# A decoder layer: input turned and norm sums between condition items, first projection item in halves, the samples' last rows as column quarters

### Which function is being tuned?

```python
def conditioned_layer(x, c, mixer, w_ada, b_ada, norm_mix, norm_ffn, w_in, w_out,
                      peer_wq, peer_keys, peer_u, peer_v):
    sh1, sc1, g1, sh2, sc2, g2 = adaln(c, w_ada, b_ada)   # silu(c) @ w_ada + b, six parts of 2048
    h = rmsnorm(x, norm_mix) * (1.0 + sc1[:, None]) + sh1[:, None]
    mixed, states = mixer(split_projection(h @ w_in))
    x = x + g1[:, None] * (mixed @ w_out)
    h = rmsnorm(x, norm_ffn) * (1.0 + sc2[:, None]) + sh2[:, None]
    x = x + g2[:, None] * peer_ffn(h, peer_wq, peer_keys, peer_u, peer_v)
    return x, states
# at the end: y_prompt = rmsnorm(xp, final_norm), y_sample = rmsnorm(xs, final_norm)
```

### Which lines change?

In the first stage the three blocks of x are turned after the first two condition groups instead of after three; the four parts of the norm sum stand before condition items 9 to 12 instead of after item 15. The norm on VectorE is made in two halves of 8 feature blocks, the first from the first three condition groups alone. The first projection item is loaded ahead of the small gate weights, and is summed in two halves over the features; the gates come after it. In the last stage the samples' x, gate and sum stay as four column quarters on 32 partitions each, straight from PSUM; the sum of squares is folded over the quarters by a matmul with `fold`, and the result is stored by four transfers on two queues.

```diff
@@ pe_mods @@
             for g in range(4):
                 for kq in range(4):
+                    if 9 <= 4 * g + kq <= 12:
+                        pe_norm(pe, 1, 4 * g + kq - 9, hT3)
                     pe_ada(pe, 4 * g + kq)
-                if g:
+                    if (g, kq) == (3, 0):
+                        pe_ada_T(pe, 2)
+                if 1 <= g < 3:
                     pe_ada_T(pe, g - 1)
-                if g < 3:
+                if g < 2:
                     pe_x(pe, g)
-            for q in range(4):
-                pe_norm(pe, 1, q, hT3)
+                if g == 1:
+                    pe_x(pe, 2)
             pe_ada_T(pe, 3)
@@ sp_in @@
-            sp.dma_start(w3[:, :, 0:24], wk[:, :, COL_GATES:COL_GATES + 24]).then_inc(sem("wsm_in"), 16)
-            sp.dma_start(w3[:, :, 24:40], wk[:, :, COL_BA:COL_BA + 16]).then_inc(sem("wsm_in"), 16)
             for m in range(IN_ITEMS):
                 load_in(sp, m)
+                if m == 0:
+                    sp.dma_start(w3[:, :, 0:24], wk[:, :, COL_GATES:COL_GATES + 24]).then_inc(sem("wsm_in"), 16)
+                    sp.dma_start(w3[:, :, 24:40], wk[:, :, COL_BA:COL_BA + 16]).then_inc(sem("wsm_in"), 16)
@@ pe_in @@
+            slot = in_seq(0) % RING
+            pe.wait_ge(full[slot], seq_full(in_seq(0)))
+            pe.wait_ge(sem("proj_moved"), 2)
+            for half in range(2):
+                for c in range(2):
+                    for k in range(8 * half, 8 * half + 8):
+                        if c == 0:
+                            h_ready(pe, 1, k)
+                        mm = pe.matmul(bank(c)[:, 0:TC], ring[:, slot, k * 256 + c * P:k * 256 + (c + 1) * P], hT3[:, k, :],
+                                       start=k == 0, stop=k == KD - 1)
+                    if half == 1:
+                        mm.then_inc(sem("proj_sum"), 1)
             pe.wait_ge(sem("wsm_in"), 32)
             for k in range(KD):
-                h_ready(pe, 1, k)
                 mm = pe.matmul(bank(2)[0:40, 0:TC], wsm[:, k * 40:(k + 1) * 40], hT3[:, k, :], start=k == 0, stop=k == KD - 1)
             mm.then_inc(sem("gates_fm"), 1)
             for m in range(IN_ITEMS):
                 i = in_seq(m)
-                pe_item(pe, i % RING, seq_full(i), 2 * m, hT3)
+                if m:
+                    pe_item(pe, i % RING, seq_full(i), 2 * m, hT3)
@@ dve_in @@
-            dve.wait_ge(sem("mod_moved"), 4)
-            step(dve, c, dve.tensor_tensor(mod3[:, 0:32, :], mod3[:, 0:32, :], bias_ada[:, 0:32].unsqueeze(2).to_broadcast([P, 32, 9]), ALU.add))
-            dve.sem_inc(sem("proj_moved"), 2)
-            dve_norm(dve, 1, norm1T, M_SH1, M_SC1)
+            dve.sem_inc(sem("proj_moved"), 2)
+            dve.wait_ge(sem("mod_moved"), 3)
+            step(dve, c, dve.tensor_tensor(mod3[:, 0:24, :], mod3[:, 0:24, :], bias_ada[:, 0:24].unsqueeze(2).to_broadcast([P, 24, 9]), ALU.add))
+            dve_norm(dve, 0)
+            dve_ada_rows(dve, 3)
+            dve_ada_T(dve, 3)
+            dve.wait_ge(sem("mod_moved"), 4)
+            step(dve, c, dve.tensor_tensor(mod3[:, 24:32, :], mod3[:, 24:32, :], bias_ada[:, 24:32].unsqueeze(2).to_broadcast([P, 8, 9]), ALU.add))
+            dve_norm(dve, 1)
@@ dve_window, new function in place of dve_add(dve, NT) and dve_scale(dve, NT) @@
+        def dve_last(dve):
+            c = sem("dve_steps")
+            dve.wait_ge(sem("summed"), G_OF[NT, 0] + 1)
+            step(dve, c, dve.tensor_tensor(oq, bank(G_OF[NT, 0] % 2), g2q, ALU.mult))
+            step(dve, c, dve.tensor_tensor(x1q, x1q, oq, ALU.add))
+            dve.scalar_tensor_tensor(R3(oq), R3(x1q), 1.0, R3(x1q), ALU.mult, ALU.mult, accum_out=sumsq[:, NT:NT + 1]).then_inc(sem("sumsq"), 1)
+            dve.wait_ge(sem("y_root"), 3)
+            step(dve, c, dve.reciprocal(yroot[:, NT:NT + 1], yroot[:, NT:NT + 1]))
+            dve.scalar_tensor_tensor(R3(x1q), R3(x1q), yroot[:, NT:NT + 1], R3(fnq), ALU.mult, ALU.mult).then_inc(sem("y_ready"), 1)
@@ act_window @@
             whole(1, 3)
+            for q in range(4):
+                mv = act.activation(fnq[32 * q:32 * q + 32, :], fnB[32 * q:32 * q + 32, 512 * q:512 * q + 512], ACT.Copy)
+            mv.then_inc(sem("spread"), 1)
             gelu(NT)
             final_root(1)
-            whole(NT, 0)
-            final_root(NT)
+            act.wait_ge(sem("third_square"), 2)
+            act.wait_ge(sem("spread"), 9)
+            act.activation(yroot[:, NT:NT + 1], bank(3)[:, 0:1], ACT.Sqrt, bias=eps_col, scale=1.0 / D).then_inc(sem("y_root"), 1)
+            act.wait_ge(sem("y_ready"), 3)
+            for q in (1, 3):
+                act.dma_start(y_s[:, 512 * q:512 * q + 512], x1q[32 * q:32 * q + NB, :]).then_inc(sem("y_done"), 16)
@@ pe_window, at its end @@
+            pe.wait_ge(sem("sumsq"), 3)
+            for q in range(4):
+                mm = pe.matmul(bank(3)[32 * q:32 * q + 32, 0:1], fold[:, 0:32], sumsq[:, NT:NT + 1], start=True, stop=True)
+            mm.then_inc(sem("third_square"), 1)
@@ sp_results @@
-            sp.dma_start(outs["y_sample"].rearrange("b t d -> (b t) d"), x1s).then_inc(sem("y_done"), 16)
+            for q in (0, 2):
+                sp.dma_start(y_s[:, 512 * q:512 * q + 512], x1q[32 * q:32 * q + NB, :]).then_inc(sem("y_done"), 16)
```

The norm of one half, and two memsets of the quarters' buffers ahead of the samples' expert search:

```diff
+        def dve_norm(dve, half):
+            c = sem("norm_steps")
+            ks, nk = slice(8 * half, 8 * half + 8), KD // 2
+            step(dve, c, dve.scalar_tensor_tensor(scl3[:, ks, :], mod3[:, M_SC1 + 8 * half:M_SC1 + 8 * half + 8, :], 1.0,
+                                                  norm1T[:, ks].unsqueeze(2).to_broadcast([P, nk, 9]), ALU.add, ALU.mult))
+            if half == 0:
+                dve.wait_ge(sem("root"), 1)
+                step(dve, c, dve.reciprocal(rstd, rstd))
...
+            for k in range(8 * half, 8 * half + 8):
                 dve.scalar_tensor_tensor(hT3[:, k, 0:T], xT3[:, k, 0:T], scl3[:, k, 0:1], rstd[:, 0:T], ALU.mult, ALU.mult
                                          ).then_inc(sem("h_scaled"), 1)
@@ dve_samp_rest @@
+            mark(c, dve.memset(x1q, 0.0))
+            step(dve, c, dve.memset(g2q, 0.0))
             dve.memset(qp, 0.0).then_inc(sem("qp_clear"), 1)
```

More of the change, by code:

```diff
@@ L352, in dve_mods @@
         def dve_mods(dve):
-            for g in range(4):
+            for g in range(3):
                 dve_ada_rows(dve, g)
-                if g < 3:
+                if g:
+                    dve_ada_T(dve, g - 1)
+                if g < 2:
                     dve_x(dve, g)
[L357 to L361, removed]
+                if g == 1:
+                    dve_x(dve, 2)
+            dve_ada_T(dve, 2)
         full_base = [192] * RING
@@ L389, in pe_norm @@
                 mm.then_inc(sem("square_sum"), 1)
-        def dve_norm(dve, n, normT, m_shift, m_scale):
+        def dve_norm(dve, half):
             c = sem("norm_steps")
[L394 to L401, removed]
+            ks, nk = slice(8 * half, 8 * half + 8), KD // 2
[4 more added lines that the diff above has]
+                step(dve, c, dve.reciprocal(rstd, rstd))
+            hs, xs = hT3[:, ks, T:TC], xT3[:, ks, T:TC]
+            step(dve, c, dve.tensor_tensor(hs, xs, rstd[:, T:TC].unsqueeze(1).to_broadcast([P, nk, NB]), ALU.mult))
+            step(dve, c, dve.tensor_tensor(hs, hs, scl3[:, ks, 1:9], ALU.mult))
+            dve.tensor_tensor(hs, hs, mod3[:, M_SH1 + 8 * half:M_SH1 + 8 * half + 8, 1:9], ALU.add).then_inc(sem("h_sample"), 1)
+            for k in range(8 * half, 8 * half + 8):
                 dve.scalar_tensor_tensor(hT3[:, k, 0:T], xT3[:, k, 0:T], scl3[:, k, 0:1], rstd[:, 0:T], ALU.mult, ALU.mult
@@ L405, in h_ready @@
         def h_ready(pe, n, k):
-            if k == 0:
-                pe.wait_ge(sem("h_sample"), n)
+            if k % 8 == 0:
+                pe.wait_ge(sem("h_sample"), 2 * (n - 1) + k // 8 + 1)
             pe.wait_ge(sem("h_prompt"), KD * (n - 1) + k + 1)
@@ L1948, in layer_program @@
         h2w = pT[:, 0:D]
-        h2s, g2s, x1s = cvR[0:NB, :], work[0:NB, 2600:2600 + D], work[0:NB, 4700:4700 + D]
+        h2s, g2q, x1q, fnq, oq = cvR[0:NB, :], work[:, 2600:3112], work[:, 4700:5212], work[:, 5212:5724], work[:, 5724:6236]
+        quarter = lambda ap, q: R3(ap[32 * q:32 * q + NB, :])
         g2B, fnB = hT[:, 0:D], hT[:, D:2 * D]
@@ L1987, in layer_program @@
         quads += [(hT3, 1, q, h2r[1]) for q in range(4)] + [(xT3, 1, q, x1r[1]) for q in range(4)]
-        quads += [(mix_s3, None, q, R3(h2s)) for q in range(4)] + [(xT3[:, :, T:TC], None, q, R3(x1s)) for q in range(4)]
-        quads += [(mod3[:, M_G2:M_G2 + KD, 1:9], None, q, R3(g2s)) for q in range(4)]
+        quads += [(mix_s3, None, q, R3(h2s)) for q in range(4)] + [(xT3[:, :, T:TC], None, q, quarter(x1q, q)) for q in range(4)]
+        quads += [(mod3[:, M_G2:M_G2 + KD, 1:9], None, q, quarter(g2q, q)) for q in range(4)]
         def rows_T(pe, n):
@@ L2003, in rows_moved @@
```

(21 more changed lines are left out.)

### What does the profiler show before the change?

One profiled execution on the slowest core, in us unless ns is written; L12 is line 12 of the kernel. 1 busy time (PEld: TensorE's weight loads), 2 busy tenths in 40 slices (PEclk: granted clock), 3 DMA queues, 4 the chain that ended last, 5 costly groups with the idle time before them and its releaser, 6 DMA issues.

```text
span 2644.6 us, 31428 instructions
## 1 busy us (share of the span) xinstructions
PE 1838.4 (70%) x11621; PEld 1203.7 (46%) x11621; DVE 1094.2 (41%) x1939; ACT 418.3 (16%) x946; POOL 703.4 (27%) x600
## 2 busy tenths in 40 slices
PE   5799999998888952676749898674444206566573
PEld 1477777877868952575635565211111102211020
DVE  2200002416674497766670007317777870000014
ACT  0100000122262221434310110201101000000011
POOL 1000000000010015534352223345653643232234
PEclk9899999999999985877869999776666557676786
DMA  9889997435037689999999999999999999999997
GB/s 385 297 308 348 327 338 247 154 84 171 5 102 234 207 274 414 413 412 412 413 419 406 419 417 418 411 416 374 394 396 393 404 392 388 333 421 421 422 420 313
DMA packets 285366, 894.06 MB, mean 338 GB/s; under 512 B 26383, under 2 KB 160579, under 8 KB 212059
## 3 DMA queue, kind: packets, MB, share of 16 engines
q0 software_dynamic: 78384, 569.78, 53.1%
q1 hardware_dynamic: 178946, 296.39, 31.9%
q10 hardware_dynamic: 27884, 25.92, 2.9%
HBM read 883.35 MB, written 17.21 MB: 341 GB/s over the span
## 4 chain that ended last, share of the span: by engine, by line
DMA 41%; PE 34%; DVE 12%; POOL 6%; issue 4%; SPq 3%; ACT 1%; DVEq 0%; POOLq 0%; PEldq 0%; ACTq 0%
DMA sb_ring<-in_peer_u_dram,sb_dist 18%; DMA sb_ring<-in_peer_v_dram,sb_modT 18%; PE ps L419 14%; POOL sb_ring L2693 6%; DVE sb_ring L2160 5%; PE ps L2613 3%; DMA sb_ring<-in_w_ada_dram 3%; PE ps L213 3%; PE ps L1913 2%; SPq L1404 2%; PE ps L2369 1%; SPq L1403 1%; PE ps L2332 1%; PE ps L752 1%; PE ps L762 1%
## 5 line engine op out<-in xcount | busy, mean ns | idle before, releaser
L2160 DVE SCALAR_TENSOR_TENSOR sb_ring<-sb_ring,sb_pT 128x2048 f32<-128x2048 f32 x264 | 603.0, 2292 | 230.7 <-DMA sb_ring<-in_peer_u_dram,sb_dist 187.6
L2693 POOL DMA_INDIRECT sb_ring<-in_peer_u_dram,sb_dist x256 | 389.4, 1521 | 545.6 <-DVE sb_ring L2160 373.3
L2613 PE MATMUL ps<-sb_ring,sb_xT 128*32 128x512 f32 x2048 | 340.2, 760 | 186.1 <-DMA sb_ring<-in_peer_v_dram,sb_modT 182.9
L2693 POOL DMA_INDIRECT sb_ring<-in_peer_v_dram,sb_modT x256 | 254.7, 995 | 551.6 <-PE ps L2613 529.5
L419 PE MATMUL ps<-sb_hT,sb_ring 128*128 128x264 f32 x1664 | 374.8, 387 | 0.0
L419 PEld LDWEIGHTS ps<-sb_hT,sb_ring 128*128 128x128 f32 x1664 | 314.8, 190 | 66.0 <-issue 13.0
L2613 PEld LDWEIGHTS ps<-sb_ring,sb_xT 128*32 128x32 f32 x2048 | 50.0, 121 | 413.9 <-DMA sb_ring<-in_peer_v_dram,sb_modT 362.8
L2448 PE MATMUL ps<-sb_ident,sb_ring 128*128 128x128 f32 x512 | 104.4, 361 | 137.3 <-DMA sb_ring<-in_cache_cmp_kv_dram 111.3
L2448 PEld LDWEIGHTS ps<-sb_ident,sb_ring 128*128 128x128 f32 x512 | 78.5, 185 | 161.0 <-DMA sb_ring<-in_cache_cmp_kv_dram 129.5
L2502 ACT ACTIVATE sb_pT<-ps 128x256 f32<-128x256 f32 x256 | 127.3, 659 | 99.0 <-PE ps L2448 99.0
L1710 PE MATMUL ps<-sb_work,sb_pT 128*64 128x512 f32 (+1 forms) x96 | 68.4, 805 | 91.6 <-ACT sb_work L1588 89.6
(11 more groups left out here) (604 smaller groups left out, 2347.6 us busy)
## 6 DMA issues: line engine op xcount, KB each, us to landing
sb_ring<-in_w_ada_dram SPq DMA_DIRECT2D x48, 2048.0 KB, 10.9
sb_ring<-in_w_in_dram SPq DMA_DIRECT2D x26, 2048.0 KB, 14.1
sb_ring<-in_peer_wq_dram SPq DMA_DIRECT2D x18, 1024.0 KB, 13.7
sb_ring<-in_cache_cmp_kv_dram SPq DMA_DIRECT2D x68, 256.0 KB, 11.8
sb_ring<-in_w_out_dram SPq DMA_DIRECT2D x8, 2048.0 KB, 8.6
sb_ring<-in_cache_cmp_kv_dram ACTq DMA_DIRECT2D x60, 256.0 KB, 9.5
sb_ring<-in_w_out_dram SPq DMA_DIRECT2D x14, 1024.0 KB, 9.4
sb_pT<-in_peer_wq_dram SPq DMA_DIRECT2D x14, 1024.0 KB, 16.3
```

The costliest lines, as they stand in the source:

```text
L2160: dve.scalar_tensor_tensor(R3(rows), R3(rows), 1.0, h2r[t] if t < NT else R3(h2w), ALU.mult, ALU.mult, accum_out=(dots if t < NT else dots ...
L2613: mm = pe.matmul(bank(G % 2)[32 * q:32 * q + 32, :], w, rows[:, 512 * q:512 * q + 512], start=j == 0, stop=j == last)
L2693: pool.indirect_dma_start(rbuf[e % NBUF], None, io["peer_u" if kind == "u" else "peer_v"][0], bass.IndirectOffsetOnAxis(index, 0)).then_in ...
```

### What were the times without the change?

| what | value |
|---|---|
| median of 3 runs | 2646.25 us (2638.49 to 2648.81) |
| profiled execution, its own time | 2646.37 us |
| its span in the profile | 2644.6 us |
| busy: TensorE, weight load, VectorE, ScalarE, GpSimd | 70%, 46%, 41%, 16%, 27% |
| chain that ended last, by engine | DMA 41%, TensorE 34%, VectorE 12%, GpSimd 6%, issue 4% |
| mean HBM rate | 341 GB/s |

### What happened to the run time?

The edit saved 0.74% of the run time.

The median fell from 2646.48 us to 2628.39 us (2625.53 to 2634.29): the ratio is 0.9926, with a 95% interval of 0.9906 to 0.9946 (the quotient of the two medians is 0.9932).

A forecast was written before the change was run, and what follows sets the result against it. The prediction took the start as bound by waits through condition-weight loads, the end by serial full-row operations on 8 partitions. Savings of 14 us and 8 us from 2646.48 us gave 2624 us, range 2616 to 2634 in 8 of 10 cases.

The forecast's parts named there:

- faster by over 0.5%: Whole kernel: the outcome case given a chance of 0.85, beside 0.12 for within 0.5% and 0.03 for slower.
- The tail: 8 us forecast: Kernel's end: quarters on 128 partitions make the last rows take about 4 us instead of 12, 8 us less.
- four passes of a quarter of 2.28 us: Kernel's end: four passes of about 0.6 us each, plus small matmul, root and reciprocal, about 4 us in all.
- The start: 14 us forecast: First stage: an earlier first projection item and gates that no longer wait save 14 us together.
- The first step: Start: first projection tile lands 5.1 us after 95.7, TensorE starts near 101 instead of 113.63, about 12.5 us sooner.
- The second: Start: gates no longer wait for scaled blocks; their 16 matmuls take 7.2 instead of 9.22 us.
- The landing: Start: the first projection tile should land one load interval, 5.1 us, after the last condition load at 95.7 us.
- The rival, the lower clock at the first item: Start: TensorE enters the first item at its lower clock, item and gates cost some 20 us more; no separate chance.
- The shift passes through to the gathers: After the start: TensorE's chain has no load up to 574 us, so the 14 us gain should reach the gathers.
- Half of h is ready before the last load: Start: half of h is made before the last condition load; the second half takes less than 7.2 us meanwhile.

### Why was the prediction right, and where a step was off?

**The main cause.** Two serial stretches, in which one step waited for the other, became shorter, and both savings reached the end. At the start, the norm sums (7.20 us), the root, the reciprocal (1.81 us), the first half of the norm and the turn of the third condition group (16 matmuls of TensorE, 1.90 us) left the stretch between the last condition item and the first product with the scaled input. From the start of that condition item to that product it took 17.85 us before (95.78 to 113.63 us) and 5.76 us after (96.63 to 102.39 us). The first projection item and the gates were done at 125.61 instead of 137.30 us. At the end, the samples' last rows took 6.61 instead of 14.86 us. With the start's part alone the kernel took 2636.76 us, with the tail's part alone 2641.59 us, beside 2647.37 us; their ratios, 0.9956 and 0.9969, multiply to 0.9925, and the whole change has 0.9926.

**Forecast of the size: 22 us; measured 18.1 us** (2646.48 less 2628.39). The range of 2616 to 2634 us held it, and faster by over 0.5% was the case. Of the 22 us, 14 were for the start and 8 for the tail.

**The tail: 8 us forecast, 8.25 us measured.** The prediction counted four passes of a quarter of 2.28 us and small steps, about 4 us in all. Before, there were five full-row steps rather than four: 2.39, 2.28, 2.28, 1.91 and 2.34 us; the first, the copy out of PSUM, has no successor. The passes after took 0.69, 0.69, 0.69 and 0.75 us, and the stores were issued 3.83 us after the sums. The count was right because a step's time followed the columns and not the partitions: the sum with x took 2.28 us for 8 partitions by 2048 and 0.69 us for 128 by 512, and the same line of the kernel before took as long on 128 partitions by 2048 (timeline of the kernel before):

```profile
2613.13 2.29 DVE L2240 TENSOR_TENSOR sb_pT<-sb_pT 128x2048 f32<-128x2048 f32 x1
...
2634.48 2.28 DVE L2240 TENSOR_TENSOR sb_work<-sb_work,sb_cvR 8x2048 f32<-8x2048 f32 x1
```

The Trainium skill says, in "VectorE: DVE Perf Modes", section "Why `tensor_reduce` can't reduce along partition axis", that each of the 128 partition lanes is an independent pipeline with no path across lanes. The trace agrees: 8 partitions and 128 took the same time for as many columns. The sum across the quarters, which lie on different partitions, was made on TensorE (0.29 us).

**The start: 14 us forecast, 11.7 us measured.** This is the term that was mis-sized, and one of its two steps had the wrong reason. The first step said that TensorE starts near 101 instead of 113.63 us, because the first projection item lands one load interval of 5.1 us after the last condition item: 12.5 us. The second said that the gates no longer wait for scaled blocks and take 7.2 instead of 9.22 us: 2 us. (That makes 14.5; 14 was written.) Measured were 11.24 us for the earlier start and 0.44 us for item and gates together.

*The landing.* The last condition item started at 96.63 instead of 95.78 us, and the load of the first projection item landed at 102.35 us, 5.7 us after that and not 5.1. Its slot in the ring was not what held it: in three other kernels with the item's load ahead of the gates' it was issued at 83.52 us (norm sums put back behind the last condition item), 83.86 us (whole norm after the last condition group) and 86.59 us (the start's part alone), and it landed at 102.3 to 102.4 us in each. Nearly all packets that moved from 84 to 88 us held 2 KB or more, at 410 GB/s; from 96 to 98 us all were under 2 KB, and the rate was 349 GB/s. At these rates 2 MB take an estimated 5.1 and 6.0 us, so an interval between condition items was too short for a projection item. No run changed the packets, so this cause is not shown by itself. It was worth 0.45 us at most: the turn of the last condition group ended at 101.94 us, and the item could not have started sooner.

*The gates and the item.* In the kernel before, the gates' blocks were not what they waited for: ScalarE finished a block every 0.41 us (16 in 6.49 us), while a block's two matmuls took about 0.8 us (ten matmuls from 113.60 to 117.60 us). In these 4 us TensorE ran at a granted clock of 0.50, which costs 2.0 of the 9.22 us. After the change the first projection item comes first, and a loss of the same kind fell on it: it took 15.97 us, not 14.44. The busy times by stretch show it, those of the kernel before in the first row, those of the kernel after below (the granted clock is the last but two of the columns; the other columns are busy time and instructions of TensorE, its weight load, VectorE, ScalarE and GpSimd):

```profile
113.00:123.00 10.00, 9.37 (x33) 4.52 (x34) 5.88 (x15) 6.58 (x17) 0.00 (x0) 0.77 0.81 273
...
91.50:95.10 3.60, 3.50 (x16) 0.59 (x16) 1.03 (x3) 1.59 (x4) 0.00 (x0) 0.53 1.03 385
96.60:98.60 2.00, 1.92 (x16) 0.42 (x16) 0.00 (x0) 0.00 (x0) 0.00 (x0) 1.00 1.10 345
...
102.40:106.00 3.60, 3.60 (x10) 2.88 (x11) 3.46 (x12) 2.05 (x6) 0.00 (x0) 0.58 0.95 155
106.00:118.40 12.40, 12.40 (x57) 10.33 (x56) 1.13 (x4) 1.26 (x4) 0.00 (x0) 1.00 1.04 397
118.40:125.60 7.20, 7.20 (x36) 3.62 (x40) 0.43 (x1) 0.00 (x0) 0.00 (x0) 1.00 1.06 386
```

The first 3.6 us of the item ran mostly at the lower level of 1.2 GHz (0.58 on average), the rest at 2.4 GHz (1.00). At 0.58, 3.6 us hold about 2.1 us of full-speed work, and the 1.5 us that are missing are the difference between 15.97 and 14.44. So the gates' 7.25 us came out as forecast, but by the clock, and the item paid 1.53 us of it back. Item and gates together took from 21.73 us (with the norm sums put back behind the last condition item, at 1.00 throughout) to 24.50 us (with the whole norm after the last condition group, the first 4.7 us at 0.50).

TensorE had waited 3.89 us for condition item 14, ran that at 0.53, and then worked with short waits between. The Trainium skill says in "TensorE: Matmul & The Clock Gate", section "What's actually happening", that the throttled state is the default and that activity releases it; the same 16 matmuls at 3.50 us after that wait and at 1.92 us in the next item agree. A wait alone did not decide it: in the run with the norm sums put back, the 16 matmuls of condition item 15 took 1.92 us after a wait of 2.79 us.

**The rival, the lower clock at the first item, came true in small.** It was priced at some 20 us, for the whole item and the gates at half speed. It cost 1.5 us, because only the first 3.6 us ran slowly, and the gates of the kernel before had lost 2.0 us in the same way.

**"The shift passes through to the gathers": right, with small changes on the way.** Of the 11.7 us, 10.0 were left at the long run of projection items: 24 small transposes took 4.45 instead of 2.78 us, at a clock of 0.72 instead of 1.00 in their stretch. In a run with the start's part alone, the same 24 took 2.78 us, so the change does not cost this in every execution. Another 1.1 us went the same way (10.12 against 8.99 us in the normalisation of the heads), and 1.8 us came back in the first query product (4.78 against 6.56 us). The first row products of the gathers came 10.5 us sooner (chain of waits, the first row from the kernel before, the second from the kernel after):

```profile
981.28 2.30 DVE sb_ring L2160 x2
...
970.77 2.30 DVE sb_ring L2186 x2
```

From there to the end of the row sums both kernels needed the same: 1648.46 us before (2629.74 less 981.28), 1648.52 us after (2619.29 less 970.77). That they agree so closely is partly luck, as this stage took 1646.16 to 1651.22 us in the six profiles.

**"Half of h is ready before the last load": right, and worth something by itself.** The first half was done at 93.1 us. With the whole norm made only after the last condition group, item and gates ended at 132.84 instead of 125.61 us; 1.8 us of that lay in a condition item and 1.3 us in the projection item, both at a lower clock in that execution, so the late norm accounts for about 4 us. With the sums put back behind the last condition item, the item started 7.64 us later, and item and gates ended at 131.75 us. Neither step alone gives the 11.7 us, since each of these runs puts the reciprocal and the short steps back on the chain.

### What carries over to other kernels?

Look in the chain of waits for stretches where short steps follow each other and each waits for the last: what was taken away there reached the end here, through 1650 us of gathers, but for about 1 us. Price a VectorE step by its columns per partition; a row left on 8 partitions paid for 2048 columns (2.28 us) where quarters on 128 paid for 512 (0.69 us). After work is moved out of such a stretch, ask what becomes its next bound: here it was the load of the first item, with the turn of the last condition group 0.45 us ahead of it. Before a slow step is put down to its inputs, look at the granted clock of its stretch: the 2.0 us that the gates seemed to lose to waiting were lost to the clock, and after the change 1.5 us were lost so in the item that came first.

### What did the runs show that was not expected?

The same code of the first stage met different clock levels in different executions. The turn of the last condition group took 1.98 us in the profile of the full change (0.92 granted) and 3.62 us with the start's part alone (0.50), after waits for VectorE of 1.41 and 1.39 us; item and gates ended 2.1 us apart (125.61 and 127.75 us). Before it, condition item 15 had run at 1.00 in the first (1.92 us, after a wait of 1.60 us) and at 0.71 in the second (2.62 us, after a wait of 3.25 us).

The gather stage, whose code is the same in all the kernels but for small steps ahead of the tail, took from 1646.16 us (with the start's part alone, 2616.13 less 969.97) to 1651.22 us (with the norm sums put back behind the last condition item, 2628.13 less 976.91) between its first row products and its last row sum. Differences of 2 or 3 us of an early stage are therefore better read from the chain than from the total time.
